# Paged latent scores of the samples: page rows turned in 32x32 blocks by VectorE and scored in K=32, M=32 tiles, softmax by halves

**Profile.** One profiled execution on the slowest core, in us unless ns is written; L12 is line 12 of the kernel. 1 busy time (PEld: TensorE's weight loads), 2 busy tenths in 40 slices (PEclk: granted clock), 3 DMA queues, 4 the chain that ended last, 5 costly groups with the idle time before them and its releaser, 6 DMA issues. The chain is left out here.

```text
span 3046.3 us, 49791 instructions
## 1 busy us (share of the span) xinstructions
PE 2936.0 (96%) x20474; PEld 2708.9 (89%) x20474; DVE 1518.2 (50%) x3013; ACT 785.0 (26%) x1341; POOL 302.5 (10%) x260
## 2 busy tenths in 40 slices
PE   8999999899999999999999999999899999999998
PEld 7888899779999999999886666666799999999998
DVE  3445444444655555555554445443345555555554
ACT  4444311344111111111233333343231111111113
POOL 3101122002000000000221001123020000000001
PEclk9999999999999999999999999999899999999999
DMA  6121111761888511110122000266111121111101
GB/s 196 50 71 50 36 51 36 275 247 56 303 289 302 193 41 43 54 41 28 41 76 69 15 1 36 79 248 250 61 58 54 46 64 41 41 55 41 41 28 67
DMA packets 202683, 287.54 MB, mean 94 GB/s; under 512 B 12746, under 2 KB 174372, under 8 KB 194916
## 3 DMA queue, kind: packets, MB, share of 16 engines
q1 hardware_dynamic: 194088, 176.53, 18.1%
q0 software_dynamic: 8448, 108.93, 9.8%
HBM read 263.95 MB, written 88.40 MB: 116 GB/s over the span
## 5 line engine op out<-in xcount | busy, mean ns | idle before, releaser
L904 PE MATMUL psum<-mlp_halves,w_up 128*128 128x352 f32 x6336 | 1012.3, 321 | 0.0
L904 PEld LDWEIGHTS psum<-mlp_halves,w_up 128*128 128x128 f32 x6336 | 1008.2, 188 | 0.8
L942 PE MATMUL psum<-acts,w_down 128*128 128x352 f32 x3168 | 516.0, 323 | 4.6 <-DVE xT L1113 3.2
L942 PEld LDWEIGHTS psum<-acts,w_down 128*128 128x128 f32 x3168 | 509.8, 188 | 6.2 <-DVE xT L1113 3.8
L1113 DVE TENSOR_TENSOR xT<-xT,psum 128x352 f32<-128x352 f32 x528 | 275.1, 521 | 240.8 <-PE psum L942 240.8
L1422 PE MATMUL psum<-h_ab,w_in_halves 128*128 128x352 f32 x2016 | 341.6, 326 | 3.3 <-PEq L278 2.3
L1422 PEld LDWEIGHTS psum<-h_ab,w_in_halves 128*128 128x128 f32 x2016 | 322.8, 189 | 17.1 <-issue 10.9
L986 ACT CAST acts<-window 128x1056 fp32r<-128x1056 f32 x44 | 47.4, 1077 | 705.8 <-PE psum L942 570.8
L604 PE MATMUL psum<-mlp_halves,project_w 128*128 128x352 f32 x1152 | 188.5, 326 | 8.4 <-DVE project_w L632 8.4
L604 PEld LDWEIGHTS psum<-mlp_halves,project_w 128*128 128x128 f32 x1152 | 187.2, 191 | 9.0 <-DVE project_w L632 8.6
L981 ACT ACTIVATE conv<-conv 128x1072 f32<-128x1072 f32 x44 | 48.4, 1100 | 534.5 <-DVE conv L1087 534.5
(11 more groups left out here) (337 smaller groups left out, 3484.9 us busy)
## 6 DMA issues: line engine op xcount, KB each, us to landing
mlp_raw<-in_w_up SPq DMA_DIRECT2D x88, 512.0 KB, 5.2
out_new_a_k_s<-in_cache_a_k POOLq DMA_DIRECT2D x8, 4088.0 KB, 15.3
out_new_a_v_s<-in_cache_a_v POOLq DMA_DIRECT2D x8, 4088.0 KB, 15.1
mlp_raw<-in_w_down SPq DMA_DIRECT2D x22, 1024.0 KB, 6.4
w_in_raw<-in_w_in_ab SPq DMA_DIRECT2D x28, 512.0 KB, 4.6
xT<-x_spill SPq DMA_DIRECT2D x2, 4224.0 KB, 16.3
ws_k_rows<-in_cache_a_k SPq DMA_DIRECT2D x8, 1024.0 KB, 9.3
ws_v_rows<-in_cache_a_v SPq DMA_DIRECT2D x8, 1024.0 KB, 8.7
```

Of the source, the lines that this page charges most:

```text
L904: mm = nc.tensor.matmul(c.bank[TILES * part + n][:, 0:TILE], w_up[s][:, w, part, k, :], h[:, x, k, tokens_of(n)], start=k + w + x == 0, st ...
L942: mm = nc.tensor.matmul(c.bank[6 + t % 2][:, 0:TILE], w_down[:, w, s, o * P:(o + 1) * P], acts[s][:, x, tokens_of(n)], start=s + w + x == ...
```

**Timings so far.**

| the samples' latents in the profiled execution | measured |
|---|---|
| first transpose to last weighing matmul | 1963.07 to 2149.6 us |
| in 2030 to 2050 us: busy PE, PEld, DVE, ACT | 19.79, 14.29, 8.75, 7.17 us |
| granted clock from 1960 to 2130 us | 1.00 |
| DMA in 2030 to 2050 us | share 0.67, 255 GB/s |
| DMA in 2050 to 2070 us (beside the reload of xT) | share 0.98, 395 GB/s |
| one maximum over 128x512 of PSUM, DVE | 0.692 us |
| waits of TensorE for the page gathers, in all | 2.6 us |
| GpSimd's issue of one gather | 0.94 us |
| merge and w_uv, after the last weighing | 2149.6 to 2167.4 us |

**Task.**

```python
def mla_scores(q_lat, q_rope, c, kr):
    return (jnp.einsum('bthc,bkc->bhtk', q_lat, c) + jnp.einsum('bthr,bkr->bhtk', q_rope, kr)) * MLA_SCALE

past_c = c_pool[page_table].reshape(B, -1, C_KV_LORA)
past_kr = kr_pool[page_table].reshape(B, -1, C_ROPE)
s_past = mla_scores(q_lat, q_rope, past_c, past_kr)
s_new = jnp.where(tri, mla_scores(q_lat, q_rope, cf, krf), -jnp.inf)
p = jax.nn.softmax(jnp.concatenate([s_past, s_new], axis=-1), axis=-1)
o_lat = einsum('bhtk,bkc->bthc', p[..., :npast], past_c) + einsum('bhtk,bkc->bthc', p[..., npast:], cf)
o = jnp.einsum('bshc,chv->bshv', o_lat, w_uv).reshape(B, S, C_HEADS * C_V_DIM)
```

**Patch.** VectorE now turns the page rows in the buffer itself, in 32x32 blocks, two instructions a round; a round's 1024 keys then stand as 256 on each quarter of the partitions, with 10 blocks of 32 features. TensorE scores half a sample (two rounds) in 80 matmuls of K=32, M=32 and 256 columns: for each block of features two column groups (the rounds) and, innermost, four row groups (the quarters), each row group into a bank of its own. The queries are laid out on each quarter by 24 small DMAs at the start of the stage. The maximum, the exponentials and their bias are taken for each half (64 partitions), so each half of a sample has its own maximum. The ring of latents grows from 7 to 10 rounds and is released a sample at a time; the turned keys lie in xT's place, so that xT's reload comes after the last score; w_uv is loaded earlier. The probabilities are transposed by TensorE as before, and all of their copies are ScalarE's. The waits' bookkeeping is left out below.

```diff
...
-    RING, ROTARY_RING, EARLY = 7, 3, 2
+    RING, ROTARY_RING, EARLY = 10, 3, 2
+    TURNED_RING = 4
...
-    UNITS, P_UNITS = 5, 3
+    Q = P // QUARTERS
+    LATENT_BLOCKS, ROTARY_BLOCKS = C_KV // Q, C_ROPE // Q
+    FEATURE_BLOCKS = LATENT_BLOCKS + ROTARY_BLOCKS
     KEYS = PAST_LEN // QUARTERS
+    HALF = KEYS // QUARTERS // 2
+    P_UNITS = 3
...
+        places = [95488, 95488 + slot, 33792, 33792 + slot] + [125824 + x * slot for x in range(4)]
+        pages.latent += [c.at(f"pages_sb{s}", [P, RUN, C_KV], F32, places[s - pages.EARLY]) for s in range(pages.EARLY, RING)]
         latent, rotary = pages.latent, pages.rotary
-        ql = sb("ls_ql", [P, LC, DEC_BATCH, 32])
-        qr = sb("ls_qr", [P, 2, DEC_BATCH, 32])
-        part = sb("ls_part_max_sb", [P, 3])
+        turned_size = FEATURE_BLOCKS * RUN * Q
+        spare_x = c.xT[:].rearrange("p k t -> p (k t)")
+        keys_T = [spare_x[:, s * turned_size:(s + 1) * turned_size] for s in range(TURNED_RING - 1)]
+        keys_T += [c.at("keys_T_sb", [P, turned_size], F32, 33792 + 2 * slot)[:]]
+        keys_T = [t.rearrange("p (f k n) -> p f k n", f=FEATURE_BLOCKS, k=RUN) for t in keys_T]
...
+        ql = spare_x[:, ends[0]:ends[1]].rearrange("p (l b q) -> p l b q", l=LC, b=DEC_BATCH)
+        qr = spare_x[:, ends[1]:ends[2]].rearrange("p (b q) -> p b q", b=DEC_BATCH)
+        probs = c.at("ls_probs", [P, KEYS + SAMPLES], F32, 60416)
+        by_run = probs[:, 0:KEYS].rearrange("p (k i n) -> p k i n", k=RUN, i=QUARTERS)
+        probs_T = c.at("ls_probs_T", [P, RUN + 1, P], F32, 95488 + 2 * slot)
+        qT = c.at("ls_qT", [P, FEATURE_BLOCKS, DEC_BATCH, Q], F32, 125824 + 4 * slot)
...
+        w_uv = latent[2][:].rearrange("p k e -> p (k e)").rearrange("p (l n) -> p l n", l=LC)
+        group_scores = c.scores_of_groups[:, :, 0:2 * HALF]
...
+                wait(sp, q_permuted, 1)
+                for i in range(QUARTERS):
+                    for r in range(ROTARY_BLOCKS):
+                        sp.dma_start(qT[quarter(i), LATENT_BLOCKS + r], qr[quarter(r)]).then_inc(q_placed, 16)
+                wait(sp, q_permuted, 2)
+                for i in range(QUARTERS):
+                    for j in range(QUARTERS):
+                        sp.dma_start(qT[quarter(i), 0:LATENT_BLOCKS].rearrange("p (l j) b q -> p l j (b q)", j=QUARTERS)[:, :, j],
+                                     ql[quarter(j)].rearrange("p l b q -> p l (b q)")).then_inc(q_placed, 16)
                 sp.dma_start(new_causal[:], d["new_causal"]).then_inc(small_in, 16)
                 sp.dma_start(same_query[:], d["same_query"]).then_inc(small_in, 16)
+
+                wait(sp, valued, DEC_BATCH - 2)
+                sp.dma_start(w_uv, d["w_uv"][0].rearrange("(k p) h n -> p k (h n)", p=P)).then_inc(w_uv_in, 16)
                 wait(sp, scored, ROUNDS // 2)
                 sp.dma_start(c.xT[:], c.spill).then_inc(c.restored, 16)
...
+                        wait(pool, valued, (G - RING) // QUARTERS + 1)
                     pages.fetch_latents(pool, G)
                     if G >= ROTARY_RING:
+                        wait(pool, keys_turned, 2 * (G - ROTARY_RING) + 2)
...
-                        for j in range(4):
-                            if k < 4:
-                                keys = latent[s][:, (k % 2) * 4 + j, (k // 2) * P:(k // 2 + 1) * P]
-                            else:
-                                keys = rotary[:, r, 2 * j:2 * j + 2, :].rearrange("p k e -> p (k e)")
-                            mm = nc.tensor.transpose(bank_of(u)[:, j * P:(j + 1) * P], keys, c.ident[:])
-                        mm.then_inc(turned, 1)
...
+                def score(b, half):
+                    if b == 0 and half == 0:
+                        wait(pe, q_placed, 16 * QUARTERS * (ROTARY_BLOCKS + QUARTERS))
+                    rounds = (QUARTERS * b + 2 * half, QUARTERS * b + 2 * half + 1)
+                    if b >= 1:
+                        wait(pe, exped, exped_count(b - 1, half, 2))
+                    wait(pe, keys_turned, 2 * rounds[1] + 2)
+                    for f in range(FEATURE_BLOCKS):
+                        for G in rounds:
+                            for i in range(QUARTERS):
+                                mm = nc.tensor.matmul(c.bank[i][quarter(G % QUARTERS), 0:2 * HALF],
+                                                      qT[quarter(i), f, b, :], keys_T[G % TURNED_RING][quarter(i), f].rearrange("p k n -> p (k n)"),
+                                                      start=f == 0, stop=f == FEATURE_BLOCKS - 1)
+                    mm.then_inc(scored, 1)
...
+                    for k in range(RUN):
+                        if k % 4 == 0:
+                            wait(pe, copied, turn_unit(b, k // 4) + 1)
+                        for g in range(QUARTERS):
+                            nc.tensor.matmul(out_of(b)[quarter(g), 0:C_KV], probs_T[:, k, quarter(g)], latent[(QUARTERS * b + g) % RING][:, k, :],
+                                             start=k == 0, stop=g > 0 and k == RUN - 1)
...
+                for b in range(DEC_BATCH):
+                    score_new(b)
+                    score(b, 0)
+                    if b >= 1:
+                        turn_probs(b - 1)
+                        weigh(b - 1)
+                    score(b, 1)
...
+                def softmax(b, half):
+                    if half == 0:
+                        wait(act, turned, P_UNITS * b)
+                    wait(act, max_ready, max_count(b, half))
+                    rows = side(half)
+                    for x in range(2):
+                        nc.scalar.activation(by_run[rows, 4 * x:4 * x + 4].rearrange("p k i n -> p i k n"),
+                                             group_scores[rows, :, x * HALF:(x + 1) * HALF].rearrange("p i (k n) -> p i k n", n=Q), ACT.Exp,
+                                             bias=neg_max[rows, b:b + 1], accum_out=total[rows, b, x:x + 1]).then_inc(exped, 1)
+                    if half == 0:
+                        nc.scalar.activation(probs[0:Q, KEYS:KEYS + SAMPLES], new_scores[0:Q, :], ACT.Exp, bias=neg_max[0:Q, b:b + 1],
+                                             accum_out=total[0:Q, b, 2:3]).then_inc(exped, 1)
...
+                for b in range(DEC_BATCH):
+                    if b >= 1:
+                        take_probs(b - 1)
+                    softmax(b, 0)
+                    if b >= 1:
+                        take_out(b - 1)
+                    softmax(b, 1)
+                take_probs(DEC_BATCH - 1)
...
+                def turn_keys(G):
+                    s, r, to = G % RING, G % ROTARY_RING, keys_T[G % TURNED_RING]
+                    if G >= TURNED_RING:
+                        wait(dve, scored, (G - TURNED_RING) // 2 + 1)
+                    wait(dve, latents_in[s], (G // RING + 1) * 16)
+                    nc.vector.transpose(to[:, 0:LATENT_BLOCKS].rearrange("p f k n -> p k f n"),
+                                        latent[s][:].rearrange("p k (f n) -> p k f n", n=Q)).then_inc(keys_turned, 1)
+                    wait(dve, rotary_in[r], (G // ROTARY_RING + 1) * 16)
+                    nc.vector.transpose(to[:, LATENT_BLOCKS:].rearrange("p f k n -> p k f n"),
+                                        rotary[:, r].rearrange("p k (f n) -> p k f n", n=Q)).then_inc(keys_turned, 1)
+
+                def find_max(b, half):
+                    rows = side(half)
+                    wait(dve, scored, max_count(b, half))
+                    wait(dve, max_ready, max_count(b, half) - 1)
+                    nc.vector.reduce_max(part[rows, 0:QUARTERS], group_scores[rows], AX_X).then_inc(part_max, 1)
+                    if half == 0:
+                        wait(dve, new_scored, b + 1)
+                        if b >= 1:
+                            wait(dve, exped, exped_count(b - 1, 0, 3))
+                        nc.vector.tensor_tensor(new_scores[0:Q, :], out_of(b)[0:Q, C_KV:C_KV + SAMPLES], new_causal[0:Q, b, :], ALU.add).then_inc(new_taken, 1)
+                        wait(dve, new_taken, b + 1)
+                        nc.vector.reduce_max(part[0:Q, QUARTERS:QUARTERS + 1], new_scores[0:Q, :], AX_X).then_inc(part_max, 1)
+                    wait(dve, part_max, 3 * b + 2 + half)
+                    nc.vector.tensor_reduce(neg_max[rows, b:b + 1], part[rows, :], AX_X, ALU.max, negate=True).then_inc(max_ready, 1)
+
+                for G in range(QUARTERS):
+                    turn_keys(G)
                 wait(dve, small_in, 32)
+                wait(dve, q_cleared, 4)
+                for b in range(DEC_BATCH):
+                    find_max(b, 0)
+                    if b + 1 < DEC_BATCH:
+                        turn_keys(QUARTERS * (b + 1))
+                        turn_keys(QUARTERS * (b + 1) + 1)
+                    find_max(b, 1)
+                    if b + 1 < DEC_BATCH:
+                        turn_keys(QUARTERS * (b + 1) + 2)
```

(158 more changed lines are left out.)

72 lines of the change are left out of this document (13 added, 59 removed).

**Predicted.** TensorE was taken to bound the stage before. Eight samples at 5.8 us less save 46 us, the start gives back 10 to 12 us, net 33 us: 3013 us forecast, range 2998 to 3055 us.

**Outcome.** Run time stayed within half a per cent, down by 0.38%.

The changed kernel took 3035.48, 3033.03, 3034.61, 3038.40 and 3033.87 us, with a median of 3034.61 us against 3046.09 us before in the same set of runs. That is 11.5 us less; the ratio is 0.9962 (95% interval 0.9950 to 0.9974). The profiled execution has a span of 3033.6 us.

The account below looks back on a forecast made before the run.

Parts of the forecast that it names:

- TensorE's transposes go off the path: Stage before: TensorE bounds it at 21.8 us a sample; the change takes 10.4 us of transposes a sample off it.
- The prediction's 21.8 us: Kernel before: time for each sample until the last scores, within 186.5 us from first transpose to last weighing matmul.
- eight tiles of 32x32 run beside each other: TensorE's scores: four row groups and column groups overlap, 0.43 us a block, 20 blocks or 8.6 us a sample.
- the slower outcome that the prediction named: Scores: row groups do not overlap with column groups; sample 24 us, kernel about 3078 us; chance of slower 0.20.
- VectorE needs 14.8 us a sample: VectorE's turning of page rows, 2.9 us a round or 11.5 us a sample, plus 3.3 us for the maxima.
- the start gives back 10 to 12 us: Stage start: four rounds of turning and the 24 query DMAs before the first score cost some 10 to 12 us.
- a sample takes 16 us, by three loads near 15 us: Samples: VectorE 14.8, TensorE 14.6, gathers 13.3 us, handed over in bursts, give about 16 us, 5.8 us less.
- The third load: Page gathers: 5.2 MB a sample need 13.3 us at 395 GB/s.
- the reload of xT hides behind the merge: After the last score: the later reload of xT has the merge to hide behind.
- 46 us less and 12 us given back: Whole stage: eight samples at 5.8 us less save 46 us; the start gives back some 10 to 12 us.
- the prediction's net of 33 us: Whole kernel: net gain 33 us, all on the path, since the next stage waits for the merge.

Follow-up runs that it names:

- without late gathers: Changed kernel with gathers from round 10 on left out, those of rounds 4 to 9 unread, all samples computed on the first sample's rows; 3016.74 us, ratio 0.9900.

**Why the prediction was wrong.**

The prediction had 3013 us, in a range from 2998 to 3055 us. The time, 3034.61 us, lies in the range and on the faster side, but the gain is 11.5 us where 33 us were forecast. What failed is the start of the stage, and that the gathers' traffic was counted as a load of its own and at nothing for what it does to other transfers.

**That TensorE's transposes go off the path: right.** TensorE bounded the stage before, at 22.5 us from sample to sample, and its 640 transposes filled 87.2 us, 10.9 us a sample. With them gone, and 80 small score matmuls for each half of a sample in place of the wide ones, samples follow every 17.7 us. (The prediction's 21.8 us is a little low: the last scores ended at 2139.9 us, which makes 22.1 us a sample.)

**That eight tiles of 32x32 run beside each other: right.** 80 matmuls of K=32, M=32 and 256 columns took 4.48 us, 0.45 us for each set of eight, when nothing stopped the stream; the prediction had 0.43 us. The Trainium skill, page "TensorEngine Tiling (Array Packing)", section "Key Properties", says that tiles work independently, and the trace agrees, in four row groups and two column groups at once. So the slower outcome that the prediction named, four tiles at a time and 3078 us, did not come.

**That VectorE needs 14.8 us a sample: right.** Transposes of 2.30 and 0.67 us, four times, and two maxima of 1.22 us make 14.3 us before the small steps; without late gathers VectorE was busy for 14.3 of the 14.5 us of a sample.

**That the start gives back 10 to 12 us: wrong, and the largest error.** The first score came 29.5 us after the stage's start, where the prediction allowed 12 us at most for four rounds of turning and 24 query DMAs. It left out that these small DMAs share the engines with the gathers that GpSimd sends meanwhile: six of latents and five of rotary rows, 7.6 MB. VectorE had turned its rounds at 1974.9 us; TensorE waited until 1991.0 us, and from 1980 to 1990 us no engine computed. With the gathers from the fifth round on held back until the queries had landed, the latent query DMAs took 4.0 us instead of 13.7 us, the first score came 12.9 us sooner and the kernel took 3025.15 us. The 16.6 us that are left are still over the 12 us, as SyncE alone needs 15.4 us to issue the 24 DMAs. The idle time also cost clock: from 1980 to 1990 us, with TensorE idle, the granted clock was 0.50, the lower of the two levels (1.2 GHz), and in the next 10 us 0.77 on average, and the first sample's two halves took 10.35 us where two undisturbed ones take 9.0 us.

**That a sample takes 16 us, by three loads near 15 us: off by 1.7 us a sample, and for another reason.** The third load was the gathers' own time, 13.3 us a sample. VectorE did wait 14.8 us in all for pages, but with the gathers sent to buffers that nobody reads, and these waits all but gone, the kernel took 3033.66 us, the same as the changed kernel. TensorE and VectorE together allow a sample every 14.5 us. The other 3.2 us, measured between samples 2 and 7, are stops inside TensorE's stream. They vanished when the late gathers were left out (3016.74 us, 14.5 us a sample). They vanished as well when all gathers ran and the same columns were scored in 40 matmuls of 512 instead of 80 of 256, in a kernel that leaves out half of the feature products (3019.82 us, 14.5 us a sample). So the cause is neither the pages, nor the array, nor the reads of keys and writes of scores, but instructions that arrive late through full DMA engines. The trace shows their arrival: nine stops stand among the samples, all at whole multiples of 256 TensorE records from each other, and each ends 1.2 to 1.6 us after an instruction packet has landed. Without late gathers the same packets land 72 to 168 records before these places. A half has 160 matmul records and 160 weight loads in 4.48 us, 71 records per us; before, a round's 32 score records with their loads took 1.3 us, 49 per us, and the transposes a third of that, and TensorE had no such stops. The Trainium skill, page "Runtime: NRT & Kernel Launch", section "Instruction fetch mechanics", says that an engine's instructions come in blocks of 16 KiB, 256 instructions, over a DMA queue of its own, and that this is mostly hidden. The trace agrees with the size, by packets of about 16 KB and by 128 matmul records plus 128 loads between two stops. It disagrees on the hiding: nine of 25 packets were late, and 14.5 us of stops stand in the open here. Why the packets start late, by a late request or behind the gathers' packets, stays open.

**That the reload of xT hides behind the merge: right.** The next stage's first matmul waited 4.3 us for VectorE to prepare its own weights, as it did before, and the reload (13.9 us) was over by then.

In sum, 46 us less and 12 us given back leave 152.5 us for the stage (the prediction's net of 33 us is 1 us short of its own terms), and it took 172.5 us. Of the 20 us, 17.5 us lie ahead of the first score (29.5 us against 12 us) and 2.5 us behind it (143.0 us to the last weighing, against 140.5 us). That the second part came out so near is luck, as two errors nearly cancel in it: the engines fit together better than forecast, since without late gathers these 143.0 us become 126.4 us, and the traffic of the late gathers costs the 16.6 us between the two, which the sum had not at all. Of these 16.6 us the rows name 14.5 us as stops.

The main cause of the measured outcome is thus the 80 transposes a sample taken off TensorE, paid back in large part by two costs of one kind, other transfers beside the page gathers: the queries (9.5 us) and TensorE's own instructions (17.9 us). With both removed, in a kernel that leaves out the late gathers and scores every sample on the first one's rows, the time was 3004.02 us, 42 us less than before.

**What to carry to other kernels.**

When a change splits matmuls into many small tiles, count its instructions per microsecond and look at the DMA share of the same stretch: here, at 71 records per us and a share near 1.0, instruction packets arrived late, and fewer, wider instructions for the same columns won that time back. When small transfers open a stage, ask what burst they share the DMA engines with, and let the burst wait for them. A wait for data on an engine that is not the bottleneck (14.8 us here) may cost nothing; a kernel that sends the same traffic to unread buffers tells this from the traffic's own cost.

**What the runs showed of the hardware that was not expected.**

- Idle time named "issue" in the middle of TensorE's stream can be late instructions: 12.5 us in the scores with 320 records per half sample beside gathers, none with 160 beside the same gathers.
- The packets of instructions show it: 16 KB each, and a stop ended 1.2 to 1.6 us after one had landed. Beside full DMA engines they moved as fast as without the gathers (0.95 us against 0.98 us) but started later.
- Sixteen DMAs of 64 KB took 13.7 us each (median) to land beside six gathers of latents and five of rotary rows, and 4.0 us with those from the fifth round on held back.
- VectorE's 32x32 transposes ran at the same speed beside full DMA engines as beside idle ones, 2288 and 2289 ns for 2048 elements on each partition.
